# Attention masks compared behind the threshold search and transposed by DMAs instead of by TensorE

### What is the reference?

```python
index = jnp.einsum('bhqs,bqh->bqs', jax.nn.relu(dots), wib * (IDX_HEADS ** -0.5))
index = jnp.where(causal[None], index, NEG)
_, idx = lax.top_k(index, topk)            # topk = 256, queries in blocks of 128
valid = idx <= q_pos[None, :, None]
k_sel = jax.vmap(lambda kb, ib: kb[ib])(k, idx)
v_sel = jax.vmap(lambda vb, ib: vb[ib])(v, idx)
sc = jnp.where(valid[:, None], einsum(qb, k_sel) * scale, NEG)
p = jax.nn.softmax(sc, axis=-1)
```

### What was edited?

The stage of the masks is gone. The 14 comparisons stand on VectorE at the end of the search's stage, and each result is transposed by one DMA that SP issues (`dma_start_transpose`), straight into `maskT`. The compared masks need 14 places of their own: tiles 12 and 2 go to `kiT`, the others into `keep`, a new buffer that lives through the attention; it also holds the score rows of tiles 14 and 15, which are overwritten once they have been compared, and the scratch `scr`. In the first stage it holds the input's ring, which had its own buffers. Four transposes stand in the search's stage, ahead of the barrier, where SP waits only for those of tiles 12 and 2 to have landed (`ix_home`). The other ten stand in the heads' stage: four behind the first two loads of the query weights, six behind the last two. GpSimd's four multiplications of these loads stand in the heads' stage too, by positions written out by hand. VectorE waits for the 12 transposes of `ix_late` ahead of the attention.

```diff
+        def placed(gen, keys):
+            for key in keys:
+                yield key
+                next(gen)
...
-            xin = ring(st, "xin", [128, D], F32, NX)
-            sq = ring(st, "sq", [128, D], BF16, 2)
+            xin = [keep[:, k * 1024:(k + 1) * 1024] for k in range(6)]
+            sq = [keep[:, 6144 + k * 512:6656 + k * 512].bitcast(BF16) for k in range(2)]
...
-            def dve_select(t):
-            def pe_select():
-            def take_quad(e, n):
-            def act_masks():
-            def dve_masks():
+            sel_order = [12, 2, 15, 14, 11, 4, 13, 8, 6, 10, 9, 7, 3, 5]
+            N_HOME, N_NOW = 2, 4
+
+            def dve_select():
+                yield 0.0
+                for g in range(2):
+                    dve.wait_ge(ix_midv[g].s, NBIS)
+                    dve.wait_ge(ix_mid[g].s, NBIS)
+                for k in range(4):
+                    dve.wait_ge(vg_spill[k].s, 16 * 8)
+                for t, i in enumerate(sel_order):
+                    if i in (14, 13):
+                        dve.wait_ge(ix_sel.s, t)
+                    dve.tensor_scalar(out=sel_dst[i], in0=row(i), scalar1=mid[:, COL[i]:COL[i] + 1], scalar2=None, op0=ALU.is_ge).then_inc(ix_sel.s, 1)
+                    yield (t + 1) / 14
+
+            def transpose_masks(tiles):
+                for t in tiles:
+                    i = sel_order[t]
+                    sp.wait_ge(ix_sel.s, t + 1)
...
+                    sp.dma_start_transpose(out=dst, in_=sel_dst[i]).then_inc(ix_home.s if t < N_HOME else ix_late.s, 16)
+
+            def sp_select():
+                yield 0.0
+                transpose_masks(range(N_NOW))
+                sp.wait_ge(ix_home.s, 16 * N_HOME)
+
+            def sp_select_late():
+                yield -0.9
+                transpose_masks(range(N_NOW, 8))
+                yield -0.4
+                transpose_masks(range(8, len(sel_order)))
...
-            run(part(({"pe": pe_select(), "act": act_masks(), "dve": dve_masks()}, nothing)), part(load_stage(["qa"])))
+                part(({"sp": sp_select(), "dve": dve_select()}, nothing), 2.0, 3.0))
...
+                    part(({"sp": placed(qa_load["sp"], (-1.0, -0.95, -0.6, -0.5)), "pool": placed(qa_load["pool"], (-0.2, -0.1, 0.18, 0.21))}, nothing), None, None),
+                    part(({"sp": sp_select_late()}, nothing), None, None),
...
+            dve.wait_ge(ix_late.s, 16 * (len(sel_order) - N_HOME))
```

More of the change, by code:

```diff
@@ L85, in weave @@
         def weave(parts):
-            left = [[lo, k, gen, lo, hi] for k, (gen, lo, hi) in enumerate(parts)]
+            left = []
+            for k, (gen, lo, hi) in enumerate(parts):
+                if lo is None:
+                    left.append([next(gen), k, gen, 0.0, 1.0])
+                else:
+                    left.append([lo, k, gen, lo, hi])
             while left:
@@ L1025, in part @@
             return gens, leave, lo, hi
+        ix_late = sig("ix_late")
         mt_off = {c: sum(4 * x + 4 for x in range(c)) * 512 for c in range(4)}
+        keep = sbt(es_mask, "keep", [128, 7488], F32)
+        scr = keep[:, 0:3520].bitcast(BF16)
         def mask_at(j, i):
@@ L1069, in build_program @@
             row_off = {i: sum((x + 1) * 128 for x in range(2, i)) for i in TILES}
[L1070 to L1071 removed]
+            irow_all = sbt(pi, "irow", [128, row_off[14]], F32)
             NR = 4
@@ L1102, in build_program @@
             ix_sel = sig("ix_sel")
-            ix_tr = sig("ix_tr")
-            ixT_act = sig("ixT_act")
-            ixT_dve = sig("ixT_dve")
+            ix_home = sig("ix_home")
             def row(i):
+                if i >= 14:
+                    return keep[:, 3520 + (i - 14) * 1920:3520 + (i - 14) * 1920 + (i + 1) * 128]
                 return irow_all[:, row_off[i]:row_off[i] + (i + 1) * 128]
@@ L1333, in pe_select @@
-            def pe_select():
[L1334 to L1340, removed]
-                            pe.wait_ge(ixT_dve.s, (n - 4) // 4 + 1)
-                    for b in range(min(4, i + 1 - j0)):
-                        inst = pe.matmul(banks[n % 4][:, b * 128:(b + 1) * 128], lhsT=ja[t % 2][:, (j0 + b) * 128:(j0 + b + 1) * 128], rhs=identb[:, :], start=True, stop=True)
-                    inst.then_inc(ix_tr.s, 1)
-                    yield (t + 1) / 16
@@ L1359, in act_masks, with flat @@
-            def act_masks():
-                for n in range(len(quads)):
-                    if n % 4 < 3:
-                        take_quad(act, n)
-                        yield (quads[n][0] + 1) / 16
-            def dve_masks():
-                for t in range(len(sel_order) + 1):
-                    if t < len(sel_order):
-                        dve_select(t)
-                    if t >= 1:
-                        for n, q in enumerate(quads):
-                            if q[0] == t - 1 and n % 4 == 3:
-                                take_quad(dve, n)
-                    yield (t + 1) / 16
+            def flat(i):
+                return row(i).bitcast(BF16)
@@ new lines, in build_program @@
+            sel_dst = {}
+            for home, tiles in ((kiT[:, 0, :], (12, 2)), (scr, (15, 10, 9, 7, 3, 5)), (flat(15), (14, 11, 4)), (flat(14), (13, 8, 6))):
+                at_ = 0
+                for i in tiles:
+                    sel_dst[i] = home[:, at_:at_ + (i + 1) * 128]
+                    at_ += (i + 1) * 128
+            sel_order = [12, 2, 15, 14, 11, 4, 13, 8, 6, 10, 9, 7, 3, 5]
[12 more added lines that the diff above has]
+                    yield (t + 1) / 14
```

21 lines of the change are left out of this document (3 added, 18 removed).

### Where does the old version spend its time?

How to read it: one execution, slowest core, us unless ns; L and a number is a source line. 1 busy time by engine, 2 the same in 40 slices (tenths; PEclk the granted TensorE clock), 3 DMA queues, 4 the chain that set the end, 5 groups by cost and what they waited for, 6 DMA issues and landing times.

```text
span 1355.1 us, 23189 instructions; the slowest of 8 cores (1346.7 to 1355.1 us)
## 1 busy us (share of the span) xinstructions
PE 1115.0 (82%) x6637; PEld 502.0 (37%) x6637; DVE 920.4 (68%) x1349; ACT 867.9 (64%) x1396; POOL 364.7 (27%) x630
## 2 busy tenths in 40 slices
PE   1778888998947978889896666889978699999999
PEld 1432333443314432222362333333324244444434
DVE  5658888998986657777576674687564756676433
ACT  5537887998984668899764655989946822222200
POOL 3243342253343561000134364000000413243200
PEclk9999998999976988999997886999988999999999
DMA  8303220224343010000023311000001435445755
GB/s 251 108 14 92 70 64 1 83 75 130 117 128 94 1 37 15 1 1 1 21 48 101 87 63 63 1 1 1 1 0 32 109 98 151 132 133 152 221 172 201
DMA packets 138682, 104.09 MB, mean 77 GB/s; under 512 B 18112, under 2 KB 120640, under 8 KB 138304
## 3 DMA queue, kind: packets, MB, share of 16 engines
q1 hardware_dynamic: 129920, 86.87, 23.0%
q10 hardware_dynamic: 8640, 15.73, 3.4%
HBM read 82.63 MB, written 19.92 MB: 76 GB/s over the span
## 4 chain that ended last, share of the span: by engine, by line
PE 56%; ACT 13%; issue 12%; DVE 12%; DMA 3%; POOL 2%; SPq 1%; ACTq 1%; DVEq 0%; POOLq 0%
PE bank L312 34%; PE bank L993 6%; ACT sb_pT L928 4%; PE bank L1007 3%; PE bank L1016 2%; ACT sb_scr L1265 2%; PE bank L1181 2%; DVE sb_scr L1218 2%; DMA sb_stg<-w_in 2%; PE bank L1167 2%; PE bank L1018 1%; ACT sb_rec L931 1%; DMA sb_xin<-x 1%; SPq L351 1%; PE bank L1548 1%
## 5 line engine op out<-in xcount | busy, mean ns | idle before, releaser
L928 ACT ACTIVATE sb_pT<-bank 128x1024 bf16<-128x1024 f32 (+1 forms) x336 | 285.9, 911 | 31.8 <-PE bank L993 17.3
L312 PE MATMUL bank<-sb_wb,sb_hT 128*128 128x512 bf16 (+3 forms) x1024 | 195.6, 349 | 18.5 <-POOLq L79 9.4
L1319 DVE TENSOR_SCALAR_CACHE_REDUCE sb_scr<-sb_irow,sb_bmid 128x384 bf16<-128x384 f32 (+2 forms) x144 | 170.0, 1245 | 13.4 <-POOL sb_bmid L1282 11.4
L1265 ACT ACTIVATE sb_scr<-sb_irow,sb_bmid 128x2048 bf16<-128x2048 f32 (+4 forms) x80 | 133.6, 1670 | 9.5 <-POOL sb_bmid L1293 8.5
L263 POOL TENSOR_TENSOR sb_wg<-sb_stg,sb_gk 128x1024 bf16<-128x1024 f32 x24 | 48.4, 2030 | 322.9 <-DMA sb_stg<-w_in 234.1
L312 PEld LDWEIGHTS bank<-sb_wb,sb_hT 128*128 128x128 bf16 x1024 | 93.4, 101 | 105.4 <-issue 29.9
L312 PE MATMUL bank<-sb_hT,sb_wg 128*128 128x512 bf16 x544 | 130.2, 383 | 0.0
L939 DVE TENSOR_TENSOR sb_pT<-sb_pT,sb_maskT 128x1024 bf16<-128x1024 bf16 (+3 forms) x160 | 96.5, 623 | 46.2 <-ACT sb_pT L928 45.1
L1904 ACT ACTIVATE sb_sg<-bank 128x512 f32<-128x512 f32 x68 | 40.6, 597 | 133.1 <-PE bank L312 133.1
L312 PE MATMUL bank<-sb_yT,sb_wbn 128*128 128x512 bf16 x384 | 95.2, 382 | 6.5 <-DVEq L79 3.4
L993 PE MATMUL bank<-sb_qbT,sb_kbT 96*128 96x512 bf16 (+3 forms) x320 | 87.5, 355 | 14.2 <-ACT sb_pT L928 12.4
(11 more groups left out here) (248 smaller groups left out, 1985.9 us busy)
## 6 DMA issues: line engine op xcount, KB each, us to landing
sb_stg<-w_in SPq DMA_DIRECT2D x64, 512.0 KB, 4.3
sb_xin<-x SPq DMA_DIRECT2D x16, 512.0 KB, 8.9
out<-sb_oo ACTq DMA_DIRECT2D x32, 256.0 KB, 4.5
ga<-sb_maskT SPq DMA_DIRECT2D x28, 256.0 KB, 2.2
sb_hg<-ga ACTq DMA_DIRECT2D x28, 256.0 KB, 3.2
sb_stg<-w_br SPq DMA_DIRECT2D x24, 256.0 KB, 3.2
sb_stg<-w_mem SPq DMA_DIRECT2D x8, 512.0 KB, 3.7
sb_stg<-w_out SPq DMA_DIRECT2D x8, 512.0 KB, 4.5
```

Of the source, the lines that this page charges most:

```text
L312: inst = pe.matmul(ps_ap, lhsT=lhs_of(kc), rhs=rhs_of(kc), start=(kc == 0), stop=(kc == kch - 1))
L928: act.activation(out=pT[n % NP][:, :, lo:hi], in_=pairs[n % 2][:, :, lo:hi], func=AF.Exp, scale=float(scale)).then_inc(at_p.s, 1)
L1265: act.activation(out=ja[m % 2][:, 0:(i + 1) * 128], in_=row(i), func=AF.Sign, bias=mid[:, c:c + 1], scale=-1.0, accum_out=cnt[:, c:c + 1]) ...
L1319: dve.tensor_scalar(out=jv[r][:, 0:(i + 1) * 128], in0=row(i), scalar1=mid[:, c:c + 1], scalar2=0.0, op0=ALU.is_ge, op1=ALU.add, accum_out ...
```

### How fast was the old version?

| what | value |
|---|---|
| runs shown | 1354.83, 1355.52, 1356.85 us; median 1355.52 |
| profiled execution, its own time | 1356.36 us |
| its span on the slowest core (core 5) | 1355.1 us; cores 1346.7 to 1355.1 us |
| TensorE busy | 1115.0 us (82%) |
| VectorE busy | 920.4 us (68%) |
| ScalarE busy | 867.9 us (64%) |
| GpSimd busy | 364.7 us (27%) |
| DMA, mean over the span | 77 GB/s |

### Faster or slower?

New time over old: 0.9917, so faster.

| kernel | median | runs | ratio to before, 95% |
|---|---|---|---|
| before | 1355.56 us | 1354.83 to 1356.85 | |
| changed | 1344.88 us | 1344.01 to 1346.52 | 0.9917 [0.9904, 0.9929] |
| changed, another chip | 1344.48 us | beside 1356.06 us of before | 0.9924 [0.9907, 0.9942] |

The change made the kernel 10.7 us faster. The forecast was 1342.1 us, that is 13.4 us faster, within 1339.5 to 1352. Some executions of every kernel show a lower granted clock on the cores of one die or of both and take longer: medians here are over all executions, ratios and their intervals leave such executions out, and where there were many, the lowest times are given too.

The account below looks back on a forecast made before the run. The masks' stage, 25.97 us, was taken as wholly on the path, with only VectorE near capacity, slowed by GpSimd. Heads' stage 15.0 us earlier, fourth rotation +1.6, clock 0: -13.4 us, 1342.1 us, range 1339.5 to 1352.

Parts of the forecast that it names:

- The loads that stand behind 40 blocks: Third and fourth query-weight loads in SP's queue: issued by 8.5 us after the barrier, landed by 13 to 14, 5 spare.
- The last six transposes: 46 blocks in the heads' stage, 6.0 + 3.5 us beside 50 us of heads' work: no cost.
- R1: Rival: a transposed block costs 0.31 us, so SP delays the heads' stage by 7.1 us; 1349.8 us, chance 0.20.
- R3: Rival: TensorE runs the heads' first 48 matmuls at the lower clock throughout, +8.3 us; 1350.4 us, chance 0.04.
- R4: Rival: the fourth rotation's delay in the heads' stage costs nothing, as TensorE has its own gap; 1340.5 us, chance 0.09.
- The clock: TensorE's idle time ahead of the heads' stage: the start at the lower clock is already in the time, 0 us.
- The comparisons and their ends: From last thresholds to heads' stage: 14 VectorE comparisons back to back, 10.7 us; barrier and start 0.2, first start 0.17.
- The stretch that was removed: The masks' stage, from first comparison to the heads' first projection, wholly on the path: 25.97 us.
- The fourth rotation's delay: GpSimd's third and fourth multiplications in the heads' stage make this rotation 2.2 us late; TensorE stands: +1.6 us.
- The price of a block: SP's transposing DMAs: 0.13 us for each 32 KB block, taken from small-packet DMAs, with bounds to 0.58.
- The model behind it: SP's time ahead of the barrier: 47 blocks at 0.13 plus 4 instructions at 0.58 us, through at 414.5.
- R2: Rival: the barrier waits for SP block by block at 0.58 us, +13.2 us; 1368.7 us, chance with dearer prices 0.13.

Follow-up runs that it names:

- e1_split: The changed kernel with GpSimd's fourth weight multiplication placed behind the fourth rotation instead of ahead of it: 1342.99 us, ratio to before 0.9909.
- e2_loads_only: The kernel before, masks' stage kept, with only the query loads and GpSimd's multiplications moved to the heads' stage: 1350.97 us, ratio to before 0.9984.
- e5_warm: The changed kernel with 14 unused matmuls added on TensorE behind the fifth comparison: 1341.45 us, ratio to before 0.9891.
- e3_all_ahead: The changed kernel with all 14 transposes ahead of the barrier, none in the heads' stage: 1357.66 us, ratio to before 1.0013.
- e4_ten_between: The changed kernel with all ten late transposes between the second and third query load: 1351.04 us, ratio to before 0.9963.

### Why was the prediction right, and which terms were off?

**Right.** The stage of the masks left the path and the comparisons became it. SP was through ahead of VectorE, 2.3 us of spare where 1.2 was forecast. The loads that stand behind 40 blocks were issued 9.6 us after the stage's start, where 8.5 was forecast, and landed before GpSimd's turn. The last six transposes cost nothing. None of R1 to R3's waits appeared; R4's free delay did not either, since e1_split won a microsecond by removing it.

**The clock, put at 0, was about 1.4 us.** This is the step that failed: "the start at the lower clock is in the time already". It was in the time of core 5, the slowest core of the profiled execution, and the argument took the later stage of the earlier trace rows with its 12.22 us as the pattern for this one. Five of the eight cores had started the stage at the full clock, with TensorE transposing masks until just before (in e2_loads_only, where it does so too, six). The change took that work from TensorE, and all eight now start low. e5_warm shows 1.99 us between a low and a full start (75.32 less 73.33). Before, the mean over the cores was 72.49 and that of the five full starts 71.86, so 0.63 of the 1.99 was paid already, and 1.36 is what the change added. The window of 433 to 435 us in the earlier trace rows, on which the argument leaned, is of core 5 alone and begins 2 us behind the stage's start at 430.96. R3 had named the right mechanism with the wrong size: not 8.3 us for 48 matmuls at the lower clock throughout, but 2 us, since the clock does not stay low that long (on core 6 it is at 1.00 from 4 us on).

**The comparisons and their ends, put at 11.07 us, were 11.84.** The start behind the thresholds took 0.38 instead of 0.17, the 14 comparisons 11.17 instead of 10.7 (they overlap by 0.05 us at a joint instead of 0.08), the barrier 0.30 instead of 0.2. The single durations lie on the line that was used: 1.28 us for 2048 columns, 0.75 for 1024.

**The stretch that was removed** was 26.14 us from the thresholds on core 5, but 25.48 on the mean core: 0.66 less to win.

**The fourth rotation's delay, put at 1.6 us,** was 1.46: B at the full clock is 73.32 in e5_warm and was 71.86 on the five cores before. TensorE's gap is 1.31 of it on core 6, and e1_split won 1.07 back.

Together: 1.36 + 0.77 + 0.66 - 0.14 = 2.65 us less gain, 13.4 less 2.65 = 10.75, where 10.7 was measured. The terms of A and B are measured ones; that the whole agrees to a tenth is luck, given the 1 to 2 us by which the rest of the kernel differs between executions.

**The price of a block** did not enter the result, but it set the range. It was 0.17 to 0.18 us where 0.13 was taken: the row with packets of nearly the right size (16.5 ns) was the nearest, and low by a quarter. The model behind it, 0.58 us for each instruction and the blocks on top, gave 8.4 us for the first four issues, and they took 7.6 (3.33 and 4.26 us). So two errors met: the block was too cheap, and 0.58 us for each instruction was counted on top of blocks that it does not add to (7.6 us for 47 blocks is 0.16 each). With 0.18 a block and the 0.58 kept, the forecast's own sum gives 10.8 us, SP would have been 1.2 us behind VectorE in it, and the transposes not quite hidden. That this step came out right is in part luck. The Trainium skill, VectorE: DVE Perf Modes, section "The three transpose paths", has 1309 ns for one 128x128 transpose by DMA. This case's trace does not show that price for a block among many: e3_all_ahead has 0.18 us, and no run here has a block alone. The Trainium skill, Advanced Engine Details and Errata, section "DMA Advanced Topics", says that a transposing DMA is as fast as a regular one. That was nearer, but the measurement differs from it: e3_all_ahead moved 4.20 MB in 24 us, 175 GB/s with the gaps, and the loads of weights reached 321 GB/s. R2 itself is no fancy: e3_all_ahead and e4_ten_between each bring one half of it about by placing alone, and lose all or more than half of the gain.
